# Moving the output gate multiply from VectorE to GpSimd, and the wait for stored expert tiles from GpSimd to ScalarE

### What does this kernel compute?

```python
gw = (g_hot[:, :, None] * e_w[:, None, :])          # two of 16 experts per token
for g in range(N_EXPERT_GROUPS):
    a = silu(einsum('td,edf->tef', t, w_gate[g])) * einsum('td,edf->tef', t, w_up[g])
    out = out + einsum('tef,efd->td', a * gw[:, g, :, None], w_down[g])
...
x = x + g2 * hier_moe(h2, ...)                      # g2: the gate, one row per sequence
y = rmsnorm(x, final_norm_g)
```

### What was edited?

Three edits, all behind the last expert tile. The wait for the stores to `y_d` is made by ScalarE, behind its loop over extra tiles and a one-element root that brings in the table of that function; it then raises the semaphore `y_all`, which GpSimd waits for ahead of the gathers. The gate multiply of each tile is issued by GpSimd, behind all ten gathers. VectorE's order becomes `weigh(0)`, `weigh(1)`, and then for each tile `residual(j)`, `weigh(j + 2)`, `final_norm(j - 1)`.

```diff
--- before.py
+++ after.py
@@ -775,17 +775,21 @@
             with pool.If(pairs > i):
                 gather(NREG + 2 * i)
                 gather(NREG + 2 * i + 1)
-                for u in range(2):
-                    pool.wait_ge(s_yst[(NREG + u) % 2], 16 * ((NREG + 2 * i + u) // 2 + 1))
-
-        for u in range(2):
-            pool.wait_ge(s_yst[u], 16 * ((NREG + 1 - u) // 2))
+
+        pool.wait_ge(s("y_all"), 1)
         for j in range(NT):
             w = TW[j]
             for k in range(2):
                 pool.indirect_dma_start(yg[0:w, j, k, :], None, y_d,
                                         bass.IndirectOffsetOnAxis(ap=sidx[0:w, k, j:j + 1], axis=0))\
                     .then_inc(s_yg[j], 16)
+        for j in range(NT):
+            w = TW[j]
+            g2 = mod3P[0:w, 1, :] if j < QT else mod3S[0:w, 0, :]
+            pool.wait_ge(s("endld"), 96)
+            pool.wait_ge(s("ysum"), j + 1)
+            a = yg[0:w, j, 0, :]
+            pool.tensor_tensor(a, a, g2, ALU.mult).then_inc(s("ygate"), 1)
 
 
     @block.scalar
@@ -1210,6 +1214,9 @@
                     finish(2 * i + (NREG + u), u, y_tile(2 * i + (NREG + u)), 16 * i + 16 * ((NREG + 1 - u) // 2))
 
         f(stat[0:1, 62:63], epst[0:1, :], ACT.Sqrt)
+        for u in range(2):
+            act.wait_ge(s_yst[u], 16 * pairs + 16 * ((NREG + 1 - u) // 2))
+        act.sem_inc(s("y_all"), 1)
 
         def scale_first(j):
 
@@ -1850,14 +1857,6 @@
             dve.wait_ge(s("yw"), j + 1)
             stt(out=a, in0=b, scalar=w2[0:w, j:j + 1], in1=a, op0=ALU.mult, op1=ALU.add).then_inc(s("ysum"), 1)
 
-        def gate(j):
-            w = TW[j]
-            a = yg[0:w, j, 0, :]
-            if j == 0:
-                dve.wait_ge(s("endld"), 96)
-            dve.wait_ge(s("ysum"), j + 1)
-            tt_(a, a, mod3P[0:w, 1, :] if j < QT else mod3S[0:w, 0, :], ALU.mult).then_inc(s("ygate"), 1)
-
         def residual(j):
             w = TW[j]
             dve.wait_ge(s("ygate"), j + 1)
@@ -1870,11 +1869,11 @@
                 op0=ALU.mult, op1=ALU.mult).then_inc(s("fo"), 1)
 
         weigh(0)
+        weigh(1)
         for j in range(NT):
-            gate(j)
-            if j + 1 < NT:
-                weigh(j + 1)
             residual(j)
+            if j + 2 < NT:
+                weigh(j + 2)
             if j >= 1:
                 final_norm(j - 1)
         final_norm(NT - 1)
```

### What did one profiled run look like?

The page is one execution under the profiler, slowest core; times in us unless marked ns, Lnnn a source line. Parts: engine busy times, 40 slices in busy tenths (PEclk is TensorE's granted clock), DMA queues, the critical chain, the costliest instruction groups (busy, mean ns, idle before and its releaser), DMA issues.

```text
span 848.2 us, 11962 instructions
## 1 busy us (share of the span) xinstructions
PE 672.8 (79%) x4870; PEld 391.5 (46%) x4870; DVE 286.1 (34%) x688; ACT 180.0 (21%) x364; POOL 128.2 (15%) x224
## 2 busy tenths in 40 slices
PE   2196999999998779796997269959699999979800
PEld 1166888888872444352455244414244444323300
DVE  4847395761110544301463721101010111101037
ACT  3231301212224643440221001100010100101033
POOL 4300015657300133200000010000000000000040
PEclk9588999999999899978996559989799999999955
DMA  9946268573876787867516138999998629999662
GB/s 337 277 147 210 94 218 284 162 270 110 242 143 246 274 351 255 326 245 171 223 56 236 42 94 303 319 378 405 400 396 305 247 88 364 395 397 399 240 235 105
DMA packets 92910, 211.88 MB, mean 250 GB/s; under 512 B 8541, under 2 KB 15085, under 8 KB 92566
## 3 DMA queue, kind: packets, MB, share of 16 engines
q1 hardware_dynamic: 81878, 182.48, 60.6%
q0 software_dynamic: 4976, 18.37, 7.3%
q10 hardware_dynamic: 6000, 10.25, 3.4%
HBM read 197.42 MB, written 18.91 MB: 255 GB/s over the span
## 4 chain that ended last, share of the span: by engine, by line
PE 64%; DMA 10%; DVE 10%; SPq 7%; ACT 4%; issue 3%; POOL 1%; ACTq 0%; POOLq 0%; DVEq 0%
PE ps L2387 15%; PE ps L2003 11%; PE ps L2427 9%; PE ps L1892 5%; DMA whalf<-in_w_down 4%; PE ps L2302 4%; SPq L623 4%; PE ps L1973 4%; PE ps L1898 2%; SPq L588 2%; DMA whalf<-in_w_up 2%; PE ps L2203 1%; PE ps L2091 1%; PE ps L2226 1%; PE ps L2116 1%
## 5 line engine op out<-in xcount | busy, mean ns | idle before, releaser
L2387 PE MATMUL ps<-whalf,xgT 128*128 128x512 f32 (+2 forms) x576 | 174.8, 617 | 17.1 <-DMA whalf<-in_w_up 13.0
L2387 PEld LDWEIGHTS ps<-whalf,xgT 128*128 128x128 f32 (+2 forms) x576 | 67.3, 159 | 116.8 <-issue 111.9
L2427 PE MATMUL ps<-whalf,aT 128*128 128x512 f32 (+2 forms) x288 | 88.2, 634 | 13.0 <-DMA whalf<-in_w_down 11.2
L2003 PE MATMUL ps<-hT,ring 128*128 128x272 f32 x384 | 91.4, 394 | 0.0
L2003 PEld LDWEIGHTS ps<-hT,ring 128*128 128x128 f32 x384 | 71.8, 190 | 15.2 <-issue 1.4
L2302 PE MATMUL ps<-ring,mixT 128*128 128x512 f32 x128 | 58.9, 619 | 6.9 <-DVE pt L1607 6.9
L2427 PEld LDWEIGHTS ps<-whalf,aT 128*128 128x128 f32 (+2 forms) x288 | 33.4, 160 | 60.9 <-issue 58.5
L766 POOL DMA_INDIRECT xg<-h_d,gidx x12 | 11.5, 955 | 245.3 <-PE ps L1892 211.9
L2302 PEld LDWEIGHTS ps<-ring,mixT 128*128 128x128 f32 x128 | 25.0, 199 | 39.1 <-issue 31.4
L1779 DVE COPY ysb<-ps 128x512 f32<-128x512 f32 x12 | 8.3, 692 | 92.2 <-PE ps L2427 92.2
L1766 DVE SCALAR_TENSOR_TENSOR a_s<-a_t,ps 128x512 f32<-128x512 f32 x12 | 8.3, 688 | 90.3 <-ACT a_t L796 90.3
(11 more groups left out here) (395 smaller groups left out, 939.4 us busy)
## 6 DMA issues: line engine op xcount, KB each, us to landing
whalf<-in_w_up SPq DMA_DIRECT2D x32, 1024.0 KB, 14.7
whalf<-in_w_down SPq DMA_DIRECT2D x32, 1024.0 KB, 16.0
whalf<-in_w_gate SPq DMA_DIRECT2D x32, 1024.0 KB, 12.0
ada_half<-in_ada_w SPq DMA_DIRECT2D x16, 1024.0 KB, 5.2
ring<-in_cache_k SPq DMA_DIRECT2D x8, 1792.0 KB, 7.5
ring<-in_cache_v SPq DMA_DIRECT2D x6, 2048.0 KB, 10.4
ring<-in_ada_w SPq DMA_DIRECT2D x4, 2048.0 KB, 16.5
ring<-in_w_in SPq DMA_DIRECT2D x4, 2048.0 KB, 11.0
```

Of the source, the lines that this page charges most:

```text
L2003: ins = mm(ps[:, z % 2, 0:2 * NCOL], r[:, 512 * k + P * (c % 4):512 * k + P * (c % 4 + 1)], hT[:, k, 2 * h:2 * h + 2, :].rearrange("p a b ...
L2387: ins = mm(out[cols, :], xgT[b][:, k, cols], r[:, 512 * (k % 4):512 * (k % 4 + 1)], start=k == 0, stop=k == KD - 1, **tile_at(m_, n))
L2427: ins = mm(ps[cols, 6 + n2, :], aT[:, t % 2, c, cols], r[:, c0:c0 + 512], start=c == 0, stop=c == 3, **tile_at(m_, n))
```

### How long did it take before?

| | |
|---|---|
| time, median of 3 runs | 850.47 us (850.03 to 852.88) |
| the profiled execution | 850.03 us, span 848.2 us |
| PE busy | 672.8 us (79%) |
| VectorE busy | 286.1 us (34%) |
| ScalarE busy | 180.0 us (21%) |
| GpSimd busy | 128.2 us (15%) |
| chain that ended last | PE 64%, DMA 10%, DVE 10%, SPq 7%, ACT 4%, POOL 1% |

### What did the forecast say?

Behind the last expert tile, the gathers up to the first root and then a full VectorE were taken to set the end; -4.5 + 1.7 + 0.2 = -2.6 us gave 847.8 us, range 846.3 to 850.2 us.

### What happened to the run time?

Run time went up by 0.8%.

The changed kernel took 857.86 us (median of 4 runs, 855.9 to 858.37) against 850.31 us for the kernel before in the same comparison (median of 4); the ratio is 1.008, interval 1.0057 to 1.0103. It is slower, where 847.8 us was forecast. A later comparison in five rounds gave 858.04 us (10 runs) against 851.35 us (15 runs), ratio 1.0069, interval 1.0044 to 1.0093: 6.7 us.

The account below looks back on a forecast made before the run.

Parts of the forecast that it names:

- two stretches set the end: Behind the last expert tile: gathers and ScalarE's multiplies to 827.7 us, then the first root; VectorE full from 829.16 to 845.8 us.
- 4.5 us saved in the full stretch: VectorE from 829.16 us: three gates and one weighing leave, 4.8 us; about 0.3 us comes back.
- That the five gates stay ahead of the residuals, save some 0.2 us: GpSimd's gates, from about 823.3 us, stay ahead of VectorE's residuals; only the first ones cost some 0.2 us.
- GpSimd's multiply at 2.6 us: Each gate multiply of 1024 columns on GpSimd takes 2.6 us, between scaled estimates of 2.9 and 2.1 us.
- 1.7 us for the later gathers: Gathers start later behind ScalarE's wait: 1.0 us if the semaphore does not wait for load and root, 2.5 us if so.
- The rival that was named: GpSimd's multiplies take 4.8 us each beside VectorE on the same memory, end about 856 us; slower by over 0.3%: 0.08.

### Why was the prediction wrong?

The forecast of 847.8 us (847.9 us by its own terms) took 4.5 us off the kernel before and added 1.7 us for later gathers and 0.2 us for VectorE waiting on GpSimd's gates. The change made the kernel 7.5 us slower (857.86 against 850.31 us; 6.7 us in a second comparison).

**The main cause.** The gate multiply left VectorE, but on GpSimd it held VectorE back for longer than it had taken there. Each multiply of 1024 columns runs 2.34 us on GpSimd; four of the five met a VectorE operation that reads two tiles from SBUF, and such an operation does not run beside it: it took 3.36 to 3.46 us in place of 1.2 to 1.3 us. The four together cost 8.6 us of VectorE, and what was saved on it is five gates of 1.22 us, 6.1 us, some of it ahead of an idle time. With the multiplies left on GpSimd, but one operand of VectorE's weighings and final norms read from PSUM, these took 1.3 us beside the same multiplies, the stretch behind the last expert tile (from the last copy of its result out of PSUM to the end of the span) went from 47.6 to 43.2 us, and the kernel took 851.87 us, level with the kernel before (851.68 us in the same comparison, ratio 1.0003). With five GpSimd multiplies added to the kernel before that nobody waits for, it took 856.75 us, 5.1 us more, so it is the company and not the handover that costs. With the wait put back and only the gate moved, the stretch was 46.9 us, against 43.2 us before, so the gate is 3.7 us of the 4.5 us.

**Where the bound was seen: half right.** The forecast said that two stretches set the end, the gathers up to the first root and then VectorE without a gap. In the profile after, VectorE still has no gap above 0.22 us from the first reciprocal on. But the first stretch no longer ends with the root: it was ready at 832.46 us, and VectorE, held up in a residual and a weighing, came to it only at 836.49 us.

**4.5 us saved in the full stretch: the step that failed.** In its likeliest case the forecast put at nothing what GpSimd's multiplies would do to VectorE's operations. It took 4.8 us of gates and weighing away from the 16.6 us between the first reciprocal and the end, and gave 0.3 us back. The stretch takes 16.3 us after the change. The gates did leave, but two final norms of 3.46 and 3.45 us stand in it, 2.2 us each above their own duration, and these 4.4 us eat the gain. With the operands in PSUM the same stretch took 14.8 us, 3.0 us of them waits of two residuals; without these it would be 11.9 us, near the 12.1 us forecast, so the saving itself was sized well.

**That the five gates stay ahead of the residuals, save some 0.2 us: failed for the same reason.** Ahead of the first reciprocal, the first residual (3.36 us) and the fourth weighing (3.36 us) each waited 2.1 us for GpSimd. With 0.6 us for the later gathers this puts the reciprocal 4.9 us later (29.0 us behind the last copy, against 24.1 us). The forecast had 1.9 us.

**GpSimd's multiply at 2.6 us: near.** It is 2.34 us undisturbed. What was missing is what it costs the other engine.

**1.7 us for the later gathers: too much.** With only the wait for the stored tiles moved to ScalarE, the stretch behind the last tile grew by 0.6 us (43.2 to 43.8 us). The semaphore is raised 0.1 us behind the start of the table load; it waits for neither the load nor the root. The forecast had weighed 1.0 us, if the semaphore waits for nothing, against 2.5 us, if it waits for both; the first was the case, and even that was above the measured loss, as GpSimd's gather follows the semaphore after 0.26 us and the forecast had kept some 0.75 us for it.

**The rival that was named.** The forecast gave its slower end as multiplies of 4.8 us on GpSimd because VectorE works on the same memory. The place was right and the side was wrong: GpSimd was mostly first, kept its 2.34 us, and VectorE waited. It priced the end at 856 us, near the 857.86 us measured, but that is luck: no multiply took 4.8 us, and part of the 7.5 us lies ahead of the change. The chance of 0.08 for every outcome slower by over 0.3% was far too small: rows of the state-space scan in the kernel before, where VectorE's 128x384 operations on two SBUF tiles take 0.56 us when they start first and 1.35 us beside a running GpSimd multiply, showed the exclusion.

**What stays open.** Of the 7.5 us (6.7 us in the second comparison), 4.5 us lie behind the last expert tile and are accounted for to 0.2 us: 0.6 us for the wait, 3.7 us for the gate, measured apart. The rest lies ahead of it, where the change does nothing. The last copy started at 805.04 us in the one profile of the kernel before, and at 807.46 and 808.47 us in two profiles of the changed kernel. With the wait alone moved it was 805.74 us, with the gate alone 807.75 us, with the PSUM operands 806.75 us, and in the kernel before with nothing but five multiplies added at its end 808.03 us. So it can come 3 us later without any part of the change.

One place where profiles differ was found. The 32 matrix products of the output projection that start at about 436 us took 13.84 us before, at a granted clock of 1.00 (the 2.4 GHz level) from 436.5 to 444 us. They took 16.52 us after, at 0.62 in that stretch (part of it at the 1.2 GHz level), though TensorE had been busy for 9.86 of the 11.5 us ahead of it in both. That does not follow the change either: with only the idle multiplies added they took 16.68 us at 0.61, and in the second profile of the changed kernel 13.84 us at 1.00, with the last copy at 808.47 us all the same. Whether a part of 2 to 3 us belongs to the change was not settled.

### What carries over to other kernels?

Before moving an elementwise operation from VectorE to GpSimd, look at what VectorE does at that time: if it reads two SBUF tiles, up to the multiply's whole GpSimd duration (2.34 us here, against 1.22 us saved) is lost on VectorE, even if nobody waits for its result. Giving such VectorE operations one operand in PSUM removed their waits here; the residuals, which kept two SBUF tiles, still waited, and the kernel only came back to level. Moving the work to ScalarE, or to a time in which VectorE is idle, was not tried. Rows of the kernel before in which both engines are busy at once show this: compare the duration of one form of operation alone and beside the other engine.

### What did the runs show of the hardware?

- An operation of VectorE with two SBUF operands and a GpSimd multiply exclude each other for a whole instruction, in either order: VectorE 1.2 to 3.46 us, GpSimd 2.34 to 3.19 us. With one operand in PSUM there is no wait (1.27 us inside a multiply of GpSimd).
- The issue of an indirect DMA on GpSimd is caught as well, where it starts some way into a weighing of VectorE: 0.94 us as a rule, 1.33 and 1.39 us when it started 0.8 and 0.6 us behind the weighing (820.98 and 823.79 in the profile after), 1.56 us at 0.5 us behind it with only the gate moved. One that started 0.06 us behind a weighing took 0.86 us (820.63 in the kernel before).
- On GpSimd, 32 rows of 1024 columns took 2.33 us and 128 rows 2.34 us.
- Raising a semaphore from ScalarE behind a table load and a root of one element did not wait for them: 0.1 us behind the start of a load of 1.28 us.
